# Turning the gathered token rows of an expert loop on VectorE in 32x32 blocks instead of on TensorE

## The diff under test

VectorE turns the rows straight from `xg` to `xgT` with 16 transposes of 32 partitions by 256 elements, ten ahead of the product of the step before and six behind it. `xgT` becomes three places, two of them in `xT`, which is free in this stage. The transposes on TensorE and the copies of both halves are gone. A 32x32 block stays in its quadrant, so the order of the contraction index differs, and the host lays the rows of the gate and up weights out to match; their size is unchanged. The gather that reuses a place of `xg` waits for the turn instead of TensorE's transposes, and in the last round SyncE waits for the gate and up product of the second last step and for the last turn.

```diff
+        xgT = [flat_xT[:, k * KC * P:(k + 1) * KC * P].rearrange("p (k t) -> p k t", k=KC) for k in range(STEPS - 1)] + [own_xgT[:, :, :]]
...
                 if last:
-                    sp.wait_ge(xT_done, b + STEPS)
+                    sp.wait_ge(gu_done, b + STEPS - 1)
+                    sp.sem_inc(loading, 1)
+                    sp.wait_ge(xgT_ready, b + STEPS)
...
                 pool.wait_ge(idx_ready, b + STEPS + 1)
-                pool.wait_ge(xT_done, b + 1)
+                pool.wait_ge(xgT_ready, b + 1)
                 gather(b + STEPS, k)
...
-            def rows_transposes(t, k):
-                b = step_no(t, k)
-                pe.wait_ge(gathered[k], 16 * uses(t, k) + 16)
-                if begun(b):
-                    pe.wait_ge(xT_a, b)
-                    pe.wait_ge(xT_v, b)
-                for n in range(KC):
-                    mm = pe.transpose(bX[n // 4][:, (n % 4) * P:(n % 4 + 1) * P],
-                                      xg[k].rearrange("t (k c) -> t c k", c=KC)[:, n, :], c["ident"])
-                mm.then_inc(xT_done, 1)
...
-                pe.wait_ge(xT_a, b + 1)
-                pe.wait_ge(xT_v, b + 1)
+                pe.wait_ge(xgT_ready, b + 1)
...
-            def copy_rows(t, k):
-                dve.wait_ge(xT_done, step_no(t, k) + 1)
-                dve.tensor_copy(xgT[:, 4:8, :].rearrange("p k t -> p (k t)"), bX[1][:, :]).then_inc(xT_v, 1)
+            def turn_rows(t, k, first=0, end=16):
+
+                b = step_no(t, k)
+                if first == 0:
+                    dve.wait_ge(gathered[k], 16 * uses(t, k) + 16)
+                    if begun(uses(t, k)):
+                        dve.wait_ge(gu_done, b - STEPS + 1)
+                    elif k < STEPS - 1:
+                        dve.wait_ge(sh_gu_done, NT)
+                for n in range(first, end):
+                    a, q = n // 4, n % 4
+                    last = dve.transpose(xgT[k][QP * q:QP * q + QP, :, QP * a:QP * a + QP],
+                                         xg[k][QP * a:QP * a + QP, KC * QP * q:KC * QP * (q + 1)].rearrange("t (c j) -> t c j", j=QP))
+                if end == 16:
+                    last.then_inc(xgT_ready, 1)
...
+                    if not last or k + 2 < STEPS:
+                        turn_rows(*later(t, k, 2), 0, BEFORE)
                     if not last or k + 1 < STEPS:
                         hidden(*later(t, k, 1))
                     if not last or k + 2 < STEPS:
-                        copy_rows(*later(t, k, 2))
+                        turn_rows(*later(t, k, 2), BEFORE, 16)
                     if not last:
                         one_hot(*later(t + 1, k, 1))
```

More of the change, by code:

```diff
@@ L31 @@
 TABLES = 5
+QP = P // 4
+BEFORE = 10
 class Part:
@@ L114, in moe_layer @@
         y = [xy[:, STEPS + k, :] for k in range(STEPS)]
-        xgT = s.sb("xgT", [P, KC, P])
+        own_xgT = s.sb("xgT", [P, KC, P])
         sil, hid, hidT = s.sb("sil", [P, DE]), s.sb("hid", [P, DE]), s.sb("hidT", [P, HC, P])
@@ L131, in moe_layer @@
                   xy[:, 0:2, :], xy[:, 2:4, :], two_rows(weights, 6), two_rows(weights, 7)]
-        place = xgT
+        place = own_xgT
         tok = s.sb("tok", [P, 2])
@@ L138, in moe_layer @@
         posT, selT, gateT = [early[0:E, 6 * NT * E + q * SEQ:6 * NT * E + (q + 1) * SEQ] for q in range(3)]
-        flat_xgT = xgT[:].rearrange("p k t -> p (k t)")
+        flat_xgT = own_xgT[:].rearrange("p k t -> p (k t)")
         rw = flat_xgT[:, 0:KC * E].rearrange("p (c e) -> p c e", c=KC)
@@ L176, in moe_layer @@
         hot_ready, list_done, idx_ready, listed_ready = s.sem("hot_ready"), s.sem("list_done"), s.sem("idx_ready"), s.sem("listed_ready")
-        kept, xT_done, cleared = s.sem("kept"), s.sem("xT_done"), s.sem("cleared")
+        kept, xgT_ready, cleared = s.sem("kept"), s.sem("xgT_ready"), s.sem("cleared")
         gathered = [s.sem(f"gathered{k}") for k in range(STEPS)]
         scattered = [s.sem(f"scattered{k}") for k in range(STEPS)]
-        xT_a, xT_v = s.sem("xT_copied_act"), s.sem("xT_copied_dve")
         gu_done, silu_ready, hid_ready = s.sem("gu_done"), s.sem("silu_ready"), s.sem("hid_ready")
@@ L481, in gate_up @@
                     if not paired(t, k):
-                        mm = pe.matmul(bG[:, :], xgT[:, n, :], wgu[j][:, :, n, :], start=(n == 0), stop=(n == KC - 1))
+                        mm = pe.matmul(bG[:, :], xgT[k][:, n, :], wgu[j][:, :, n, :], start=(n == 0), stop=(n == KC - 1))
                     else:
                         for h in range(2):
-                            mm = pe.matmul(bG[HP * h:HP * h + HP, :], xgT[:, n, HP * h:HP * h + HP], wgu[2 + h][:, :, n, :],
+                            mm = pe.matmul(bG[HP * h:HP * h + HP, :], xgT[k][:, n, HP * h:HP * h + HP], wgu[2 + h][:, :, n, :],
                                            start=(n == 0), stop=(n == KC - 1))
@@ L618, in _ @@
             shared_gate_up(3, 0, 8)
-            rows_transposes(-1, 2)
             shared_down(2)
@@ L624, in _ @@
             gate_up(-1, 2)
-            rows_transposes(0, 0)
             pe.wait_ge(sh_hidT_ready, NT)
@@ L629, in _ @@
             gate_up(0, 0)
-            rows_transposes(0, 1)
             pe.wait_ge(acc_ready, NT)
@@ L639, in _ @@
                         gate_up(*later(t, k, 1))
-                    if not last or k + 2 < STEPS:
-                        rows_transposes(*later(t, k, 2))
                     down(t, k)
@@ L693, in shared_copy_hidden @@
                 act.activation(hidT[:].rearrange("p c t -> p (c t)"), bH[:, 0:DE], ACT.Copy).then_inc(sh_hidT_ready, 1)
-            def copy_rows(t, k):
-                act.wait_ge(xT_done, step_no(t, k) + 1)
-                act.activation(xgT[:, 0:4, :].rearrange("p k t -> p (k t)"), bX[0][:, :], ACT.Copy).then_inc(xT_a, 1)
             def silu(t, k):
@@ L728, in _ @@
             shared_silu(3)
-            copy_rows(-1, 2)
             shared_copy_hidden(3)
             silu(-1, 2)
-            copy_rows(0, 0)
             copy_hidden(-1, 2)
             silu(0, 0)
-            copy_rows(0, 1)
             scale(-1, 2)
@@ L955, in _ @@
             shared_hidden(3)
-            copy_rows(-1, 2)
+            turn_rows(-1, 2)
             shared_sum(2)
@@ L959, in _ @@
             hidden(-1, 2)
-            copy_rows(0, 0)
+            turn_rows(0, 0)
             keep(0, 0)
@@ L963, in _ @@
             hidden(0, 0)
-            copy_rows(0, 1)
+            turn_rows(0, 1)
             one_hot(1, 0)
@@ L1138 @@
 NCH = SEQ // LC
-QP, NQ = P // 4, (TAPS + 1) // 4
+NQ = (TAPS + 1) // 4
 HQ = SEQ + 4 * (NQ - 1)
@@ L2267, in expert_layout @@
     layers, experts = w["ex_w_gate"].shape[:2]
-    parts = [w[k].reshape(layers, experts, P, -1) for k in ("ex_w_gate", "ex_w_up", "ex_w_down")]
+    rows = lambda m: m.reshape(layers, experts, 4, KC, QP, DE).transpose(0, 1, 2, 4, 3, 5).reshape(layers, experts, P, KC * DE)
+    parts = [rows(w["ex_w_gate"]), rows(w["ex_w_up"]), w["ex_w_down"].reshape(layers, experts, P, HC * D)]
     return np.ascontiguousarray(np.concatenate(parts, axis=3))
```

## The program it belongs to

```python
def expert_rows(args):
    tok, g, e = args                      # up to 128 tokens of expert e
    xb = x_pad[tok]                       # gathered rows, 128 x 1024
    h = jax.nn.silu(xb @ w_gate[e]) * (xb @ w_up[e])      # 128 x 256
    return (h @ w_down[e]) * g[:, None]                   # 128 x 1024
...
routed = jnp.zeros((n + 1, d), x.dtype).at[row_tok].add(y_rows.reshape(n_rows, d))[:n]
```

## Baseline

| what | value |
|---|---|
| time, three runs | 2024.21, 2026.97, 2030.71 us, median 2026.97 |
| the profiled execution's own time | none stated beside its span; the three times stand above |
| its span | 2022.2 us |
| TensorE matmul busy | 1949.2 us (96%) |
| VectorE busy | 748.4 us (37%) |
| ScalarE busy | 407.9 us (20%) |
| GpSimd busy | 393.0 us (19%) |
| row transposes on TensorE (L464) | 784 in 98 steps, 105.9 us |
| gate and up product (L482, L485) | 2048 instructions, 915.3 us |
| mean DMA rate over the span | 298 GB/s |

### Profiler output for the unedited kernel

The page is one execution under the profiler, slowest core; times in us unless marked ns, Lnnn a source line. Parts: engine busy times, 40 slices in busy tenths (PEclk is TensorE's granted clock), DMA queues, the critical chain, the costliest instruction groups (busy, mean ns, idle before and its releaser), DMA issues. The chain is left out here.

```text
span 2022.2 us, 26516 instructions
## 1 busy us (share of the span) xinstructions
PE 1949.2 (96%) x8550; PEld 974.8 (48%) x8550; DVE 748.4 (37%) x1957; ACT 407.9 (20%) x905; POOL 393.0 (19%) x385
## 2 busy tenths in 40 slices
PE   8998999999999999998999999999999999999997
PEld 4453544444444444444447666554444444444443
DVE  4863442222222222245443775352222222222227
ACT  3113111111111111111002775021111111111111
POOL 0003001111111111100111998200111111111110
PEclk9999999999999999998999999999999999999999
DMA  7266957999999999977500000965999999999977
GB/s 245 60 135 244 364 206 310 398 414 400 414 398 383 398 398 404 403 312 318 116 35 1 1 2 23 418 240 218 389 401 407 411 412 390 401 408 417 380 317 326
DMA packets 118833, 602.57 MB, mean 298 GB/s; under 512 B 38668, under 2 KB 42764, under 8 KB 80496
## 3 DMA queue, kind: packets, MB, share of 16 engines
q1 hardware_dynamic: 91120, 535.72, 67.3%
q0 software_dynamic: 27648, 65.99, 8.3%
HBM read 544.08 MB, written 92.27 MB: 315 GB/s over the span
## 5 line engine op out<-in xcount | busy, mean ns | idle before, releaser
L482 PE MATMUL moe_bank<-moe_weights,moe_xgT 128*128 128x512 f32 x1024 | 462.1, 605 | 16.8 <-DMA moe_weights<-in_ex_weights 16.4
L482 PEld LDWEIGHTS moe_bank<-moe_weights,moe_xgT 128*128 128x128 f32 x1024 | 191.7, 192 | 236.9 <-issue 219.2
L849 DVE TENSOR_TENSOR moe_hid<-moe_sil,moe_bank 128x256 f32<-128x256 f32 x98 | 41.3, 421 | 664.7 <-ACT moe_sil L704 664.7
L352 POOL DMA_INDIRECT y<-moe_xy,moe_rows x94 | 95.0, 1011 | 922.5 <-DVE moe_idx L829 539.4
L515 PE MATMUL moe_bank<-moe_weights,moe_hidT 128*128 128x512 f32 x512 | 230.5, 593 | 0.0
L485 PE MATMUL moe_bank<-moe_weights,moe_xgT 128*64 128x512 f32 x512 | 226.6, 595 | 0.0
L485 PE MATMUL moe_bank<-wide,moe_xgT 128*64 128x512 f32 x512 | 226.6, 595 | 0.0
L704 ACT ACTIVATE moe_sil<-moe_bank 128x256 f32<-128x256 f32 x98 | 37.7, 384 | 663.7 <-PE moe_bank L482 462.4
L857 DVE TENSOR_SCALAR moe_xy<-moe_bank,moe_sgate 128x512 f32<-128x512 f32 x98 | 73.6, 751 | 208.0 <-PE moe_bank L515 138.5
L337 POOL DMA_INDIRECT moe_xy<-h,moe_idx x98 | 100.2, 1022 | 251.6 <-issue 197.3
L515 PEld LDWEIGHTS moe_bank<-moe_weights,moe_hidT 128*128 128x128 f32 x512 | 92.5, 191 | 93.4 <-issue 93.4
(11 more groups left out here) (406 smaller groups left out, 2474.3 us busy)
## 6 DMA issues: line engine op xcount, KB each, us to landing
moe_weights<-in_ex_weights SPq DMA_DIRECT2D x96, 2048.0 KB, 19.6
moe_weights<-in_ex_weights SPq DMA_DIRECT2D x96, 1024.0 KB, 18.2
wide<-in_ex_weights SPq DMA_DIRECT2D x34, 2048.0 KB, 23.3
wide<-in_ex_weights SPq DMA_DIRECT2D x34, 1024.0 KB, 15.2
y<-moe_xy SPq DMA_DIRECT2D x8, 4096.0 KB, 28.2
moe_weights<-y SPq DMA_DIRECT2D x16, 1024.0 KB, 19.3
wide<-y SPq DMA_DIRECT2D x8, 1024.0 KB, 14.2
odd_win<-in_od_w_in_heads SPq DMA_DIRECT2D x1, 4288.0 KB, 20.4
```

The costliest lines, as they stand in the source:

```text
L352: pool.indirect_dma_start(out=y_dram[:, :], out_offset=IndirectOffsetOnAxis(ap=rows[k][:, 0:1], axis=0), in_=y[k], in_offset=None, bounds_ ...
L482: mm = pe.matmul(bG[:, :], xgT[:, n, :], wgu[j][:, :, n, :], start=(n == 0), stop=(n == KC - 1))
```

## Forecast, written ahead of the run

A ring of gather, turns, scaling and scatter was taken to bound the expert loop at 12.4 us a step against 12.16; 23 us added over 92 steps, less some 10 us for sooner gathers, gave 2040 us, range 1990 to 2085.

## Measured

Run time went up by 7.8%.

The changed kernel takes 2186.12 us (median of four runs, 2179.2 to 2192.0) against 2028.84 us for the kernel before: a ratio of 1.0784, with a 95% interval of 1.0754 to 1.0813. It is slower by 157 us, beyond the upper end of the forecast range (2085 us).

What follows compares the result with a forecast made beforehand.

Steps and rivals of the forecast that it cites:

- TensorE and the DMA engines both close to their limit: Expert loop before the change: TensorE busy 503.45 of 514 us in the first layer, DMA share 0.96 at 393 GB/s.
- A DMA floor of 11.7 us a step, so that 0.45 us a step could come back: Expert loop: DMA engines need 0.96 x 12.16 = 11.7 us a step, limiting the gain to about 42 us.
- A turn at 0.37 us: VectorE in the expert loop: each transpose priced from the one-hot pair, 3.7 us for ten, 2.2 us for six.
- A ring of gather, turns, scaling and scatter over two steps, 24.8 us: Expert loop: one gather's issue to the next sets 12.4 us a step, adding 23 us over 92 steps.
- Gathers landing sooner once the DMA engines have gaps: Expert loop: gathers landing earlier than 14.8 us after issue, some 10 us set against the added 23 us.
- The start of a layer taken as unchanged: Stretch ahead of each layer's expert loop: expected to take the same time as before, as was the layer's end.
- The strongest way to the other side: Expert loop: turns at 0.30 us or gathers two microseconds sooner, about 1987 us; chance of faster by over 0.3%: 0.33.

## Afterwards

### Why the forecast had the side right and the size wrong

**The main cause.** Sixteen turns take VectorE 7.2 us a step, and they stand, in one in-order stream, ahead of what others wait for: the one-hot table that TensorE's list product needs, and the scaling and scatter behind which the next gather goes. With only one turn of sixteen the kernel took 2028.95 us instead of 2186.12, so the turns are the whole loss. From 1118.3 us before, the two expert loops went to 1239.6, 121 us longer. Making the one-hot table ahead of the turns took 79 us of this back (2105.21 us in all), turning rows gathered one step earlier, the wrong rows but the same work, took 92 us back (2094.14), and both together 131 us, all of it (2063.27). The two overlap, for both holds lie on one chain. The other 41 us are at the starts of the two layers.

**TensorE and the DMA engines both close to their limit: right for the kernel before.** From 500 to 850 us its TensorE was busy for 341.85 of 350 us and the DMA share was 0.97.

**A DMA floor of 11.7 us a step, so that 0.45 us a step could come back: wrong.** It was worked out as share times period, as if the share could reach 1.00 over the whole loop. With one turn of sixteen the loops took 1111.9 us, 12.1 us a step, against 12.16 before, at a share still of 0.96 and 396 GB/s. So a step takes 12.1 us as long as all weights are loaded, and the microsecond taken from TensorE became waiting for weights (25.8 instead of 8.1 us in 350, or 0.6 us a step) and slower products (0.3 us a step, below). Whether the rate of the DMA engines sets the 12.1 us, or the chain of a place that comes free, its load and its product, was not separated: in the kernel with both changes of order the DMA share fell to 0.33 from 700 to 702 us, while SyncE waited for a place, and it issued its next two loads at 701.6 and 702.7. That most of the freed microsecond was worth something, and the loads hid it, is shown by leaving out three quarters of the down weights' reloads: then the kernel without transposes and with one turn took 1926.01 us and the kernel before 1997.78, 72 us apart and 0.87 us a step in the loops.

**A turn at 0.37 us: too low.** It measured 436 ns, and ten in a row took 4.47 us, so sixteen cost 7.2 us rather than 5.9. The price came from a merged row of two one-hot instructions, 0.75 us for both; in the list of instructions by form the same ones (L816) have a mean of 417 ns each, so in that row they overlapped. The section on the TRN2 errata of the Trainium skill's page VectorE: DVE Perf Modes gives (N + 151) / 0.96 GHz for a float32 operation of two tensors; for 256 elements that makes 424 ns, an estimate within 3% of what the turns took, though a turn has one input.

**A ring of gather, turns, scaling and scatter over two steps, 24.8 us: the right parts, the wrong ring.** The turns do wait for a gather, but in about one step of three, and the ring closes over a whole round of three steps, 40.4 us on the mean instead of 36.5. The step of the forecast that failed is that nothing but VectorE, GpSimd and the gather stood in it. It left out that the one-hot table, now behind six turns, holds TensorE's list product, and TensorE takes its products in order: the gate and up product behind the list is then late for a reason that has nothing to do with its own operands. On the chain that ended last, one round of 42.0 us holds, besides the forecast's parts, the list product (1.1 us), a gate and up product (8.77 us), SiLU, one more hidden product and six more turns. This timeline of the changed kernel shows the table (L794), made behind the six turns (L829), ending the 2.34 us that TensorE waited ahead of the list product (L457):

```profile
726.91 2.69 DVE L829 STREAM_TRANSPOSE xT<-moe_xy 32x256 f32<-32x256 f32 x6
...
729.63 0.76 DVE L794 TENSOR_TENSOR moe_hot<-const_sb,moe_posb 128x256 bf16<-128x256 f32 x2
...
730.55 1.09 PE L457 MATMUL moe_bank<-moe_entry,moe_hot 128*128 x8 [2.34 <-DVE moe_hot L794]
...
731.59 8.80 PE L474 MATMUL moe_bank<-moe_weights,xT 128*128 128x512 f32 x16
```

That the side came out right is in part luck. With what was measured in the changed kernel, 11.4 us for the median gather and 7.2 us for sixteen turns, the forecast's ring is 24.8 - 3.4 + 1.3 = 22.7 us, or 11.4 us a step, and would have slowed nothing. It took the one late gather in three, and TensorE in the ring.

**The clock was left out.** The gate and up product behind such a wait mostly took 8.7 to 9.9 us in the changed kernel, and 7.11 us without one. The stretches show the granted clock at a mean of 0.81 during one of them, after idle time of TensorE ahead of it; part of it thus ran at 1.2 instead of 2.4 GHz:

```profile
1802.00:1812.40 10.40, 8.27 (x35) 3.69 (x31) 8.94 (x22) 1.35 (x3) 0.00 (x0) 1.00 0.94 375
1812.40:1821.30 8.90, 8.90 (x19) 3.67 (x20) 4.72 (x13) 0.01 (x1) 2.03 (x2) 0.81 0.99 408
```

The kernel before has such slow products too, 2 of 20 between 500 and 870 us against 8 of 19 in the changed one. On the mean of 500 to 850 us the sixteen instructions took 7.30 us before and 7.86 after, and 7.79 with one turn of sixteen; the busy times of their groups, in this order:

```profile
L482 PE MATMUL moe_bank<-moe_weights,moe_xgT 128*128 128x512 f32 x299 | 136.4, 610 | 8.1 <-DMA moe_weights<-in_ex_weights 8.1
```

```profile
L474 PE MATMUL moe_bank<-moe_weights,xT 128*128 128x512 f32 x272 | 133.6, 648 | 1.3
```

```profile
L474 PE MATMUL moe_bank<-moe_weights,xT 128*128 128x512 f32 x299 | 145.6, 644 | 25.8 <-DMA moe_weights<-in_ex_weights 25.8
```

A round has two such products, so the clock is, as an estimate, some 1.1 of the 3.9 us that a mean round grew by. What it costs alone was not tried. Not every wait is followed by it: here are two products that waited and were slow, the first from the kernel before, the second from the one with the table made first, and then one of each that waited and was not slow:

```profile
595.48 8.83 PE L482 MATMUL moe_bank<-moe_weights,moe_xgT 128*128 128x512 f32 x16 [1.82 <-DMA moe_weights<-in_ex_weights]
```

```profile
698.50 8.80 PE L474 MATMUL moe_bank<-moe_weights,xT 128*128 128x512 f32 x16 [1.37 <-DVE xT L829]
```

```profile
558.00 7.13 PE L482 MATMUL moe_bank<-moe_weights,moe_xgT 128*128 128x512 f32 x16 [1.57 <-DMA moe_weights<-in_ex_weights]
```

```profile
585.64 7.11 PE L474 MATMUL moe_bank<-moe_weights,xT 128*128 128x512 f32 x16 [1.37 <-DVE xT L829]
```

The Trainium skill's page TensorE: Matmul & The Clock Gate, Part 1, has the clock follow how busy the engine has been lately. The traces agree in direction: with rows gathered a step earlier, where TensorE's longest wait for a table was 0.9 us, the mean granted clock from 500 to 850 us was 1.00, and in the changed kernel 0.96.

**Gathers landing sooner once the DMA engines have gaps: right, and of little use.** The median fell from 14.8 to 11.4 us, but the gather in the ring still took 14 to 18 us in the second layer's chain of waits. Why that one of the three lands so late was not tried.

**The start of a layer taken as unchanged: wrong, by 41 us.** There three sets of sixteen turns stand undivided in VectorE's stream, with too little other work beside them. In the changed kernel the second step's gate and up product waited for its turns (6.38 us idle), then ran 9.54 us, and the list product after the next set waited 5.08 us more for the table:

```profile
313.26 7.17 DVE L829 STREAM_TRANSPOSE xT<-moe_xy 32x256 f32<-32x256 f32 x16
...
320.54 9.54 PE L474 MATMUL moe_bank<-moe_weights,xT 128*128 128x512 f32 x16 [6.38 <-issue]
...
330.86 7.17 DVE L829 STREAM_TRANSPOSE xT<-moe_xy 32x256 f32<-32x256 f32 x16
...
338.81 0.26 PE L457 MATMUL moe_bank<-moe_entry,moe_hot 128*128 128x10 bf16 x4 [5.08 <-DVE moe_hot L790]
```

With one turn of sixteen in all sets but the first of each layer, the two starts together cost 7.6 us more than before instead of 40.8.

**The strongest way to the other side did not exist.** It had the DMA floor give 1987 us once the ring was short enough. With one turn of sixteen, the kernel took 2028.95 us, no less than before. With older rows and the table first, the loops were 9.8 us shorter than before, the ends 7.7 us longer, and the total 2063 us, because of the starts.

### What to carry to other kernels

Before moving work off an engine, ask whether its time is worth anything: a loop at a DMA share of 0.97 gave nothing for a microsecond a step of TensorE, and share times period is no floor. When work moves to an engine with much idle time, list what stands behind it in that engine's stream and put first what others wait for, here the small table and not the long turns; check each wait by what is queued behind it as well. And price the stages around the loop, where nothing hides the work: here they held 41 of 157 us.

### What the runs showed of the hardware

- A 32-partition turn of 256 float32 elements took 432 to 443 ns, and ten in a row 4.47 us: back to back they did not overlap. A turn here reads 32 partitions of `xg` and writes 32 partitions of `xgT`, which are other ones in 12 of the 16 turns: a 32x32 block does not have to stay in the quadrant (32 partitions) that it is read from.
- VectorE could be busy for 265 of 350 us (76%) beside full weight loads without slowing the loop, once nothing waited behind it: DMA share 0.96 at 397 GB/s, the same as with 82 us of VectorE work (396 GB/s).
- A gather's landing went with the length of the loads beside it more than with the DMA share. Medians from 500 to 850 us, gather and 2048 KB load: 14.9 and 21.2 us at a share of 0.97 (before), 14.8 and 21.8 at 0.96 (one turn), 13.6 and 13.0 at 0.96 (table first), 13.3 and 13.5 at 0.97 (older rows), 11.4 and 11.3 at 0.90 (the changed kernel).
- The same gate and up product of 16 instructions took 7.0 to 7.1 us at full clock. Behind idle stretches of TensorE of 1.4 us and up to 6.4 us it took 8.5 to 9.9 us in many cases, and 7.1 us behind others of up to 1.6 us.
